# Later loads at the start of a two-layer backbone kernel, rotation tables in the token stream, gate projections two tiles behind

**Profile.** How to read it: one execution, slowest core, us unless ns; L and a number is a source line. 1 busy time by engine, 2 the same in 40 slices (tenths; PEclk the granted TensorE clock), 3 DMA queues, 4 the chain that set the end, 5 groups by cost and what they waited for, 6 DMA issues and landing times.

```text
span 1262.4 us, 21467 instructions; the slowest of 8 cores (1249.3 to 1262.4 us)
## 1 busy us (share of the span) xinstructions
PE 1031.8 (82%) x7260; PEld 533.9 (42%) x7260; DVE 669.7 (53%) x1509; ACT 670.5 (53%) x971; POOL 505.7 (40%) x491
## 2 busy tenths in 40 slices
PE   1599998899999999996485673752579998899998
PEld 0245554455555556443332332421234444344443
DVE  3359884334344333205875867768346665255343
ACT  1056657788989999347565574652234443322200
POOL 2179994121111111104864856647045454123100
PEclk9789999899999999998687787875889999899999
DMA  9961100933401000200010100008553334411158
GB/s 194 163 137 67 66 19 5 158 49 60 68 2 31 2 1 2 50 1 1 1 26 1 26 2 1 2 2 184 138 179 100 101 104 143 72 51 34 67 174 293
DMA packets 38671, 87.63 MB, mean 69 GB/s; under 512 B 6545, under 2 KB 23569, under 8 KB 37410
## 3 DMA queue, kind: packets, MB, share of 16 engines
q0 software_dynamic: 18224, 29.36, 15.2%
q1 hardware_dynamic: 20338, 56.89, 14.2%
HBM read 98.81 MB, written 16.79 MB: 92 GB/s over the span
## 4 chain that ended last, share of the span: by engine, by line
PE 63%; DVE 10%; issue 9%; DMA 8%; POOL 5%; ACT 5%; DVEq 0%; SPq 0%; another core or an unknown queue 0%; ACTq 0%; POOLq 0%
PE psum L492 12%; PE psum L1386 9%; PE psum L453 7%; PE psum L1220 7%; PE psum L771 5%; DMA arena<-ada_w 4%; PE psum L751 2%; PE psum L282 2%; PE psum L287 2%; PE psum L1395 2%; PE psum L760 2%; PE psum L279 2%; PE psum L293 2%; POOL arena L1090 2%; DVE arena L1324 2%
## 5 line engine op out<-in xcount | busy, mean ns | idle before, releaser
L515 ACT ACTIVATE arena<-psum 128x1024 bf16<-128x1024 f32 x288 | 272.0, 1069 | 25.9 <-PE psum L453 16.9
L492 PE MATMUL psum<-arena 128*128 128x129 bf16 x2304 | 185.4, 222 | 8.2 <-DVE arena L533 6.1
L492 PEld LDWEIGHTS psum<-arena 128*128 128x128 bf16 x2304 | 131.6, 98 | 79.0 <-issue 64.0
L453 PE MATMUL psum<-arena 64*128 64x512 bf16 x576 | 112.5, 388 | 2.8 <-ACT arena L515 1.6
L1386 PE MATMUL psum<-arena 128*128 128x512 bf16 x512 | 112.9, 384 | 0.0
L1004 DVE SCALAR_TENSOR_TENSOR arena<-arena,psum 128x128 f32<-128x128 f32 x272 | 75.8, 340 | 55.4 <-PE psum L815 39.0
L590 POOL TENSOR_TENSOR arena<-arena 128x4 f32<-128x4 f32 x16 | 16.3, 1018 | 216.2 <-DVE arena L555 216.2
L771 PE MATMUL psum<-arena 128*128 128x512 bf16 (+1 forms) x320 | 89.9, 451 | 1.5 <-ACTq L109 1.5
L1220 PE MATMUL psum<-arena 128*128 128x512 bf16 x384 | 87.9, 387 | 0.0
L1090 POOL TENSOR_TENSOR arena<-arena 128x512 bf16<-128x512 f32 x64 | 81.9, 1308 | 4.9 <-DVE arena L1004 4.9
L1386 PEld LDWEIGHTS psum<-arena 128*128 128x128 bf16 x512 | 50.6, 99 | 61.8 <-issue 3.0
(11 more groups left out here) (184 smaller groups left out, 1923.8 us busy)
## 6 DMA issues: line engine op xcount, KB each, us to landing
arena<-x SPq DMA_DIRECT2D x32, 512.0 KB, 4.5
out<-arena SPq DMA_DIRECT2D x32, 512.0 KB, 5.5
arena<-ada_w POOLq DMA_DIRECT2D x12, 1024.0 KB, 13.3
arena<-out SPq DMA_DIRECT2D x16, 512.0 KB, 6.0
arena<-even_w_A POOLq DMA_DIRECT2D x4, 1024.0 KB, 58.2
arena<-even_w_out SPq DMA_DIRECT2D x8, 512.0 KB, 4.8
arena<-odd_w_D POOLq DMA_DIRECT2D x4, 1024.0 KB, 13.0
arena<-odd_w_out SPq DMA_DIRECT2D x8, 512.0 KB, 4.1
```

What stands on the lines that cost most here:

```text
L453: mm = pe.matmul(k.bank(3 + 2 * (g % 2) + m), lhsT=k.qkT[rows, 4 + b // 4, j * 128:(j + 1) * 128], rhs=k.qkT[rows, b // 4, q0:q0 + 512], s ...
L492: mm = pe.matmul(acc_of(k, m, t)[:, 0:129], lhsT=k.Et[g % 3][:, m * 512 + t * 128:m * 512 + (t + 1) * 128], rhs=k.vaug[:, j, b // 4, 0:129 ...
L515: e = act.activation(out=k.Et[g % 3], in_=k.psum[:, 3 + 2 * (g % 2):5 + 2 * (g % 2), :].rearrange("p b n -> p (b n)"), func=AF.Exp)
```

**Old kernel.**

| what | value |
|---|---|
| median of 3 runs | 1263.91 us |
| the profiled execution: its own time, span of the slowest core | 1263.58 us, 1262.4 us |
| spans of the eight cores | 1249.3 to 1262.4 us |
| busy over the span: PE, DVE, ACT, POOL | 82%, 53%, 53%, 40% |
| loads of the start, KB in the profile: rows, ctx (2), x (1), cosines | 1536, 2 x 512, 512, 512 |
| chunk of ada_w or even_w_A | 1024 KB each |
| rotation tables and what follows them on DVE (lines 170 to 177) | 19.03 to 24.79 us |
| first modulation of a tile (DVE, line 334) | 52.75 us |
| end of the last gate projection | 201.34 us |
| from 100 to 180 us: busy of PE, DVE and POOL in 20 us | 20.0, 17.2 to 18.1, 19.3 to 19.5 us |

**Computes.**

```python
def adaln(cond, w, b):
    m = jnp.matmul(jax.nn.silu(cond), w) + b
    return jnp.split(m, 3, axis=-1)

def modulate(t, gain, shift, scale):
    return rms_norm(t, gain) * (1 + scale) + shift

def even_layer(...):
    shift, scale, gate = adaln(c[:, None, :], ada_w, ada_b)
    shift_c, scale_c, gate_c = adaln(c_ctx, ada_w, ada_b)
    pl = split_cols(jnp.matmul(modulate(x, norm_g, shift, scale), w_in), EVEN_SPLITS)
    pc = split_cols(jnp.matmul(modulate(ctx, norm_g, shift_c, scale_c), w_in), EVEN_SPLITS)
...
    k_c = attn_heads(pc[1], qk_gain[1])
    v_c = pc[2].reshape(bn, ctx.shape[1], A_HEADS, 2 * A_HEAD_DIM)
    q_l = attn_heads(pl[0], qk_gain[0], rope) * q_scale
    k_l = attn_heads(pl[1], qk_gain[1], rope)
    v_l = pl[2].reshape(bn, n, A_HEADS, 2 * A_HEAD_DIM)
...
    y = jnp.concatenate([attn_out(o_al) * jax.nn.silu(pl[3]), hgrn_out(o_bl) * jax.nn.silu(pl[8])], axis=-1)
```

**Change tried.** The loads of the rows, of ctx and of the first x tile now wait on SyncE: rows and ctx for the first chunk of ada_w, the x tile and the cosines for the fourth. The rotation tables and the sums for lambda move from `dve_ada` to the head of step 2 of `dve_proj`. The gate projection of a tile leaves the step of its q, k and v: `gate_tiles` puts those of tiles 2 to 8 two steps later than before; steps 12 and 15 have two gates each, after which tiles 11 and 12 are one step late and tiles 14 to 17 in their old step.

```diff
--- before.py
+++ after.py
@@ -126,11 +126,13 @@
 def sp_ada(k):
     sp, w, s = k.sp, k.w["sp"], k.s
     sp.dma_start(out=k.pack, in_=k.pack_d).then_inc(s["consts"], 16)
+    w.wait_ge(s["wada0"], 16)
     sp.dma_start(out=k.adab, in_=k.rows_d.partition_broadcast(128)).then_inc(s["adab"], 16)
-    for t in range(3):
+    for t in range(2):
         sp.dma_start(out=k.xt[t], in_=norm_source(k, t)).then_inc(s["xt%d" % t], 16)
-        if t == 0:
-            sp.dma_start(out=k.cs, in_=k.cs_d).then_inc(s["adab"], 16)
+    w.wait_ge(s["wada3"], 16)
+    sp.dma_start(out=k.xt[2], in_=norm_source(k, 2)).then_inc(s["xt2"], 16)
+    sp.dma_start(out=k.cs, in_=k.cs_d).then_inc(s["cs"], 16)
 
 
 def pool_ada(k):
@@ -160,21 +162,7 @@
         cp = dve.tensor_copy(out=k.csB[:, r, :, :], in_=k.csT[:, :, r:r + 1].to_broadcast([128, 8, 128]))
     cp.then_inc(s["tab"], 1)
     dve.tensor_scalar(out=k.gqk[:, 0:64], in0=k.gqk[:, 0:64], scalar1=0.125, scalar2=None, op0=ALU.mult).then_inc(s["tab"], 1)
-    w.wait_ge(s["tab"], 2)
-    w.wait_ge(s["adab"], 32)
-    for p in range(2):
-        for half in range(2):
-            to, of = slice(32 * half, 32 * half + 32), slice(64 * p + 32 * (1 - half), 64 * p + 32 * (1 - half) + 32)
-            g_to = k.gqk[:, 64 * p + 32 * half:64 * p + 32 * half + 32].unsqueeze(1).to_broadcast([128, 16, 32])
-            g_of = k.gqk[:, of].unsqueeze(1).to_broadcast([128, 16, 32])
-            dve.tensor_tensor(out=k.tabC[:, :, p, to], in0=k.cs[:, :, 0:32], in1=g_to, op=ALU.mult)
-            dve.scalar_tensor_tensor(out=k.tabS[:, :, p, to], in0=k.cs[:, :, 32:64], scalar=1.0 if half else -1.0, in1=g_of, op0=ALU.mult, op1=ALU.mult).then_inc(s["tab"], 1)
-    dve.tensor_scalar(out=k.gS, in0=k.gS, scalar1=1.0 - LAM_INIT, scalar2=None, op0=ALU.mult)
-    dve.tensor_tensor(out=k.lamb[:, 0:64], in0=k.lamb[:, 0:64], in1=k.lamb[:, 64:128], op=ALU.mult)
-    dve.tensor_tensor(out=k.lamb[:, 128:192], in0=k.lamb[:, 128:192], in1=k.lamb[:, 192:256], op=ALU.mult).then_inc(s["lam"], 1)
-    w.wait_ge(s["lam"], 1)
-    dve.tensor_reduce(out=k.lamt[:, 0:1], in_=k.lamb[:, 0:64], op=ALU.add, axis=AX.X)
-    dve.tensor_reduce(out=k.lamt[:, 1:2], in_=k.lamb[:, 128:192], op=ALU.add, axis=AX.X).then_inc(s["lam"], 1)
+    w.wait_ge(s["adab"], 16)
     dve.tensor_scalar(out=k.adab[:, D:2 * D], in0=k.adab[:, D:2 * D], scalar1=1.0, scalar2=None, op0=ALU.add).then_inc(s["row"], 1)
     w.wait_ge(s["row"], 1)
     for i, n in enumerate(ADA_FIRST):
@@ -191,6 +179,25 @@
                 dve.tensor_tensor(out=k.bc[r][:, cols], in0=k.bc[r][:, cols], in1=k.adab[:, D + n * 512:D + (n + 1) * 512], op=ALU.mult).then_inc(s["bc"], 1)
 
 
+def dve_tables(k):
+    dve, w, s = k.dve, k.w["dve"], k.s
+    w.wait_ge(s["tab"], 2)
+    w.wait_ge(s["cs"], 16)
+    for p in range(2):
+        for half in range(2):
+            to, of = slice(32 * half, 32 * half + 32), slice(64 * p + 32 * (1 - half), 64 * p + 32 * (1 - half) + 32)
+            g_to = k.gqk[:, 64 * p + 32 * half:64 * p + 32 * half + 32].unsqueeze(1).to_broadcast([128, 16, 32])
+            g_of = k.gqk[:, of].unsqueeze(1).to_broadcast([128, 16, 32])
+            dve.tensor_tensor(out=k.tabC[:, :, p, to], in0=k.cs[:, :, 0:32], in1=g_to, op=ALU.mult)
+            dve.scalar_tensor_tensor(out=k.tabS[:, :, p, to], in0=k.cs[:, :, 32:64], scalar=1.0 if half else -1.0, in1=g_of, op0=ALU.mult, op1=ALU.mult).then_inc(s["tab"], 1)
+    dve.tensor_scalar(out=k.gS, in0=k.gS, scalar1=1.0 - LAM_INIT, scalar2=None, op0=ALU.mult)
+    dve.tensor_tensor(out=k.lamb[:, 0:64], in0=k.lamb[:, 0:64], in1=k.lamb[:, 64:128], op=ALU.mult)
+    dve.tensor_tensor(out=k.lamb[:, 128:192], in0=k.lamb[:, 128:192], in1=k.lamb[:, 192:256], op=ALU.mult).then_inc(s["lam"], 1)
+    w.wait_ge(s["lam"], 1)
+    dve.tensor_reduce(out=k.lamt[:, 0:1], in_=k.lamb[:, 0:64], op=ALU.add, axis=AX.X)
+    dve.tensor_reduce(out=k.lamt[:, 1:2], in_=k.lamb[:, 128:192], op=ALU.add, axis=AX.X).then_inc(s["lam"], 1)
+
+
 def pe_ada(k):
     pe, w, s = k.pe, k.w["pe"], k.s
     w.wait_ge(s["tab"], 1)
@@ -253,6 +260,33 @@
     ev = act.copy(out=k.qkT[:, lo:8, t * 128:(t + 1) * 128], in_=k.bank_bf(7).rearrange("p (c n) -> p c n", n=128)[:, lo:8, :])
     w.at(ev, s["qktr"], t + 1)
     ev.then_inc(s["qkT"], 1)
+
+
+def gate_tiles(step):
+
+    if step < 12:
+        return [step - 3] if step >= 5 else []
+    if step == 12:
+        return [9, 10]
+    if step == 15:
+        return [13, 14]
+    return [step - 2] if step < 15 else [step - 1]
+
+
+def pe_gate(k, t):
+    pe, w, s = k.pe, k.w["pe"], k.s
+    w.wait_ge(s["wA3"], 16)
+    w.wait_ge(s["g_out"], t - 2)
+    for c in range(8):
+        mm = pe.matmul(k.bank(5), lhsT=k.hT[:, c, t * 128:(t + 1) * 128], rhs=k.wA[3][:, c, :], start=(c == 0), stop=(c == 7))
+    mm.then_inc(s["g"], 1)
+
+
+def act_gate(k, t):
+    act, w, s = k.act, k.w["act"], k.s
+    ev = act.activation(out=k.gateA[:, t - 2, :], in_=k.bank(5), func=AF.Silu)
+    w.at(ev, s["g"], t - 1)
+    ev.then_inc(s["g_out"], 1)
 
 
 def pe_proj(k):
@@ -267,6 +301,8 @@
             for c in range(8):
                 mm = pe.transpose(out=pt[:, c, :], in_=k.xb[t % 2][:, c * 128:(c + 1) * 128], identity=k.identB)
             mm.then_inc(s["tr"], 1)
+        for t in gate_tiles(step)[:-1]:
+            pe_gate(k, t)
         if 0 <= step - 1 < N_TOK:
             t = step - 1
             lhs = k.hT[:, :, t * 128:(t + 1) * 128]
@@ -286,12 +322,8 @@
             for c in range(8):
                 mm = pe.matmul(k.bank(4), lhsT=lhs[:, c, :], rhs=k.wA[2][:, c, :], start=(c == 0), stop=(c == 7))
             mm.then_inc(s["v"], 1)
-            if t >= 2:
-                w.wait_ge(s["wA3"], 16)
-                w.wait_ge(s["g_out"], t - 2)
-                for c in range(8):
-                    mm = pe.matmul(k.bank(5), lhsT=lhs[:, c, :], rhs=k.wA[3][:, c, :], start=(c == 0), stop=(c == 7))
-                mm.then_inc(s["g"], 1)
+        for t in gate_tiles(step)[-1:]:
+            pe_gate(k, t)
         if 0 <= step - 3:
             pe_qk_transpose(k, step - 3)
 
@@ -305,6 +337,8 @@
             ev.then_inc(s["hT"], 1)
         if step + 2 < N_TOK:
             act_square_x(k, step + 2)
+        for t in gate_tiles(step)[:-1]:
+            act_gate(k, t)
         if 0 <= step - 1 < N_TOK:
             t = step - 1
             b, lo = 2 * (t % 2), 0 if t >= 2 else 512
@@ -315,18 +349,17 @@
             ev = act.copy(out=k.vaug[:, t, :, 0:128], in_=k.bank(4).rearrange("p (h n) -> p h n", n=128))
             w.at(ev, s["v"], t + 1)
             ev.then_inc(s["v_out"], 1)
-            if t >= 2:
-                ev = act.activation(out=k.gateA[:, t - 2, :], in_=k.bank(5), func=AF.Silu)
-                w.at(ev, s["g"], t - 1)
-                ev.then_inc(s["g_out"], 1)
+        for t in gate_tiles(step)[-1:]:
+            act_gate(k, t)
         if 0 <= step - 3:
             act_qk_out(k, step - 3)
 
 
 def dve_proj(k):
     dve, w, s = k.dve, k.w["dve"], k.s
-    w.wait_ge(s["tab"], 6)
     for step in range(-1, N_TOK + 2):
+        if step == 2:
+            dve_tables(k)
         if step + 1 < N_TOK:
             t = step + 1
             r = 1 if t < 2 else 0
@@ -345,6 +378,7 @@
             w.at(red, s["sqk"], t + 1)
             red.then_inc(s["qss"], 1)
             if t >= 2:
+                w.wait_ge(s["tab"], 6)
                 for p in range(2):
                     dve.tensor_tensor(out=c4[:, p], in0=pq[:, p], in1=k.tabC[:, t - 2, p, :].unsqueeze(1).to_broadcast([128, 8, 64]), op=ALU.mult)
             w.wait_ge(s["qss"], qss_before(t) + 1)
```

**Estimate beforehand.** The prediction took the kernel's start as bound by loads (41.98 us waiting on ada_w chunks). Earlier chunk, tables and gates summed to about +1 us, the clock added 1 to 4: 1266.5 us, range 1262 to 1270.5.

**After the run.** Run time stayed within half a per cent, up by 0.5%.

The changed kernel took 1270.53 us (median of 5 runs) against 1264.32 us of the kernel before on the same chip: ratio 1.005, interval 1.003 to 1.007, slower. Timed again later, it took 1268.1 us against 1261.88 us: 1.0046, interval 1.0031 to 1.006. In some executions, of either kernel, the cores of one die show a lower granted clock and take some per cent longer: the medians in this document contain them, the ratios and intervals are of the others alone, so that a ratio can differ a little from that of the two medians.

What follows compares the result with a forecast made beforehand.

Steps and rivals of the forecast that it cites:

- Earlier chunk: Later loads at the start: last ada_w chunk, and all up to the modulation of tile 2, 4 to 5 us earlier.
- Tables: Eight table operations directly ahead of tile 3's modulation on VectorE: cost 5.7 us, step 3's transposes at 72.5 to 73.5.
- Gates: Steps 3 and 4 without gates: step 5 near 88, 3 us earlier at best; two postponed gates, 3.5 us, paid later.
- Clock: TensorE idling some 5 us ahead of step 3 and 2.6 ahead of step 5: slower matmuls add 1 to 4 us.
- Nothing behind the stage changes.: After the last gate projection: no change in time claimed.

**Why the prediction was wrong.**

The prediction said slower, 1266.5 us with a range of 1262 to 1270.5; the kernel took 1270.53 us where the kernel before took 1264.32 on the same chip, 6.2 us more instead of some 2.5. The direction and the mechanism were right; the steps that failed are sizes. The first was the gain by later loads, put at 4 to 5 us from a price of 5 us for each MB: tile 0 was scaled 1.6 and 3.2 us earlier in two profiles. The second was the stretch from step 3 to step 5 with the gates deferred, put at some 4 us shorter on the slowest core, so that step 5 would begin 3 us earlier: the stretch was only 1.6 us shorter there (17.4 us, and 15.2 once idle matmuls kept the clock up), and step 5 began 2.1 us later.

(Step s of the token stream begins with TensorE's transposes of token tile s; the stage is all up to the last gate projection.) The main cause of the loss: the rotation tables and lambda sums, hidden at 19 to 25 us before, now stand on VectorE directly ahead of the scaling of token tile 3 (66.1 to 71.8 us of the slowest core), and TensorE idles for them. From the scaling of tile 0 to the transposes of step 3 the changed kernel takes 24.7 us in the mean of the cores, the kernel before 19.4: 5.3 us. With the tables alone moved back ahead of the fourth modulation chunk (and the cosines with them) the kernel took 1262.44 us, with 1262.22 for the kernel before, a ratio of 1.0004 where the change has 1.005.

The second cause works only with the first. With late tables step 3 is late, and then the weights of the gate projections have landed by themselves. Deferring the first gates then removes no wait; it takes matmuls out of two steps in which TensorE waits for VectorE and GpSimd anyway, and puts them where TensorE is full. With the gates alone moved back the stretch from step 3 to step 5 held two gates more and took only 0.7 us longer (17.3 us against 16.6 to 16.7), and from the scaling of tile 0 to the end of the stage it was 3.5 us less (152.6 against 156.1 and 156.2); the kernel took 1263.93 us with 1262.22 for the kernel before (1.002).

With rows and ctx loaded late in all four, the two parts can be set side by side: neither late tables nor deferred gates 1.0008, deferred gates without late tables 1.0004, late tables without deferred gates 1.002, both 1.005 and 1.0046. Deferring the gates costs nothing while the tables are early and 0.3% when they are late; the late tables without it cost 0.1%, no more than the noise. So there is hardly a loss without the late tables, and its greater part comes only when both stand together.

Point by point:

- Earlier chunk, "4 to 5 us earlier". This is the first term mis-sized. The fourth chunk landed 1.8 us earlier in the mean of the cores in the first profile and 2.7 us in the second (42.7 and 41.8 against 44.5, worked out from the first matmuls on it), 2.3 us on the slowest core of the first. The price of 5 us for each MB was a difference: the chunk's landing at 46.5 us less 29 us that four chunks alone would need, over 3.5 MB. The 29 us let the first chunk come as quickly as the second, four times 6.3 us from 4 us on. The changed kernel shows that it does not: with only 0.3 MB of constants beside it the first chunk landed at 14.0 us in the mean. Estimated again from that, four chunks alone need 14.0 us and three times 6.3, some 33 us, and the 3.5 MB cost 11.6 us in the mean of the cores, 3.3 us for each MB. The runs bear this out: the four profiles with the 0.5 MB of cosines behind the fourth chunk have it at 42.3 us in the mean, the two with the cosines ahead of it at 43.9 (1.6 us for 0.5 MB), and the two with the loads of before at 44.2. The page of the kernel before has the same price:

```profile
q0 software_dynamic: 18224, 29.36, 15.2%
q1 hardware_dynamic: 20338, 56.89, 14.2%
...
HBM read 98.81 MB, written 16.79 MB: 92 GB/s over the span
```

SyncE's queue (q1) took 14.2% of the engines' span for 56.89 MB, 3.2 us for each MB. The GpSimd queue (q0), which makes bfloat16 of float32 on the way, took 15.2% for 29.36 MB written, 6.5 us for each. But it reads twice what it writes: 58.7 MB, which with the 40.1 MB that SyncE's queue read gives the page's 98.81. For each MB read it is 3.3 us, the same as SyncE's. This is why in the first 20 us the kernel before moved 196 GB/s and the changed one, with mostly casting loads, 128, at the same busy share of the DMA engines (PE, PEld, DVE, ACT, POOL busy, clock, DMA share, GB/s), before first:

```profile
0.00:20.00 20.00, 0.00 (x0) 0.00 (x0) 3.46 (x6) 2.65 (x4) 8.69 (x16) 1.00 0.90 196
```

```profile
0.00:20.00 20.00, 5.64 (x16) 2.05 (x16) 2.36 (x4) 1.50 (x2) 7.94 (x14) 1.00 0.89 128
```

Behind this the Trainium skill, "DMA: Bandwidth & Descriptors", section "Anatomy of one DMA — SWDGE (gpsimd) path", fits a load of the GpSimd queue as about 2.0 us plus its bytes at 436 GB/s. For the 2 MB that a chunk reads that is an estimate of 6.8 us. This case's trace does not agree for the first chunk, which landed at 12.6 to 14.9 us, some 11 to 13 us after its issue at 1.6 us, with only the 0.3 MB of constants and its successors beside it; the measurement decides.

- Tables, "5.7 us" on the path and step 3 at 72.5 to 73.5 us. The cost was right: 5.3 us in the mean, 5.0 on the slowest core. The start of step 3 was not, since it counted on the 4 to 5 us of the earlier chunk: on the slowest core it was 75.70 against 72.06 before, 3.6 us later instead of 0.4 to 1.4.

- Gates, "step 5 near 88, 3 us earlier than 91.04 at best". It had the form right (a chain from step 3 to step 5 that no longer contains gates but still takes 15 us, and gates owed later) and underrated the cost. With the clock kept up by idle matmuls that chain took 15.2 us on every core. In the changed kernel it took 16.7 us in the mean, 17.4 on the slowest core, where the kernel before took 19.0. In the mean step 5 began at 89.9 us, as before; on the slowest core 2.1 us later. From there to the end of the stage the owed gates cost 4.6 us; with the clock kept up it was 3.0, so 1.6 us of it is slow clock, and 3.0 us are left for the two gates, whose matmuls take 3.5.

- Clock, "adds 1 to 4 us". Right in size: 3 us of the stage, 1.4 up to step 5 and 1.6 behind it. After 6.09 us of idling eight projections of tile 2 took 3.62 us at a granted clock of 0.50, after 3.28 us of idling those of step 5 took 3.15 at 0.57, against 1.89 otherwise. With the gaps filled by idle matmuls all of these took 1.89, at a granted clock of 1.00. The Trainium skill, "TensorE: Matmul & The Clock Gate", section "Part 1: The HAM clock gate", describes two states of the gate, which passes half or all of the pulses, 1.2 or 2.4 GHz. The trace agrees: 0.43 us from matmul to matmul in the slow group, 0.22 in the fast ones.

- "Nothing behind the stage changes." The trace shows nothing to the contrary, but cannot prove it: from the last gate to the end of the span the mean of the cores was 1056.4 us before and 1054.8 and 1054.9 after.

On the slowest core of the first profile the sum is: start 1.4 us earlier, tables 5.0 later, step 3 to step 5 1.6 shorter, from step 5 on 4.6 longer, in all 6.7 us later (208.0 against 201.3). By the prediction's terms, without its clock, it was 4 to 5 earlier, 5.7 later, 4 shorter, 3.5 longer.

Summed for the mean of the cores, averaging the two profiles of the changed kernel: start 2.4 us earlier, tables 5.3 later, step 3 to step 5 3.7 shorter, from step 5 on 4.6 longer, in all 3.7 us later. The time is set by the slowest core, and there the stage ended 5.3 to 6.2 us later (207.2 and 208.0 us, against 201.9 for the last core before). The timed runs say the same: in the second timing the mean of the cores was 3.5 us longer than before and the slowest core 5.8 us. A prediction from one core's rows does not see this. Part of it is the clock: core 0, which idled only 0.95 us ahead of step 3 and kept its clock there, ended the stage at 199.4 us, no later than before. It isn't all: with the gaps filled the slowest core was still 4.0 us longer than before, the mean 2.4. What makes the rest is open.

Left open, too: the four kernels with only a part of the change (tables moved back, gates moved back, both moved back, and the gates deferred in the kernel before) end the stage on average 0.1 to 0.9 us before the kernel of before, and yet three of them measured 0.08 to 0.2% slower, two with intervals above 1. About 1 to 2.5 us are thus not found in the stage. One profile of each is not enough to say where they are.

**What to carry to other kernels.**

Work that is taken off an early, idle stretch of an engine has to be put into another idle stretch, not just "into the stream": ask what waits for that engine's next instruction, and put it behind that. Price a load by the time that the engines take for each MB that it reads, from the page's row of its queue, and keep the start-up of the first load out of that price. Before matmuls are deferred past a wait, look whether the step is also bound by another engine's chain: then it gets no shorter, and the matmuls come back where TensorE is full. And when two parts of a change both cure the same wait, price them together, since the first may have removed what the second was for.

**What was unexpected in the hardware.**

- A transfer through GpSimd's queue with a cast from float32 to bfloat16 took twice the engine time of SyncE's plain ones for each MB written (6.5 against 3.2 us), but the same for each MB read (3.3 us). The first of four such loads, with next to nothing beside it, landed only at 14.0 us in the mean of the cores; the third and fourth came 8.4 and 7.2 us after the ones ahead of them.
- Idle matmuls that kept the clock at 2.4 GHz shortened the stage by 3 us although they added 8 us of TensorE work, but only about 1.6 us of it (1268.1 to 1266.48 us, the intervals of the ratios overlapping) showed in the kernel's time.
- The eight cores, with the same program, had the fourth chunk between 40.0 and 44.6 us, so a bound from one core's profile is worth only some 2 us either way.
